# Hymba-style decoder step on one core: the last 256 tokens of the final projection with tokens on partitions, narrow step sizes, an early memory load, and the sample step among the Z thirds

## What was changed

- The step-size projection holds the high part of its weights, 16 columns of zeros and the low part side by side (48 columns), and multiplies each of `xh` and `xl` by all of them: 48 products in place of 72. The two parts are added on VectorE, after ScalarE has copied them out before the end of phase R.
- The recurrence's share of the output projection begins with two output tiles abreast in place of one, and two small TensorE jobs beside it move from places 10 and 13 to 13 and 16.
- The memory tokens get a tile of their own, loaded once the last scan step's decay products are done, not after the phase has ended.
- The first half of scan step 0 (sample tokens) is issued after the second third of the first Z projection, and its Z thirds are copied out one step later.
- The last 256 tokens are put on partitions in two blocks of 128: the activations are the stationary operand and the weights move, in groups of 384, 256 and 384 channels. The residual is added by products with the identity. Mean and variance come from VectorE's statistics instructions, and each row is normalised by two operations a group, with gain and bias spread over the partitions by a load.

```diff
 RAW, SLOTS = 3, 3
-D_BCAST, D_TURN = 10, 13
+D_BCAST, D_TURN = 13, 16
 STEPS = 2 * NC + NG
 HALVES = 2 * NC
 AHEAD = SLOTS - 1
 PARTS = 4
+M_ROOM = 48
 
...
 
-LN_COLS = ((0, 400), (400, 400), (800, 256))
+LN_COLS = ((0, 400), (400, 400))
+TAIL = 800
+TAILS = (T - TAIL) // P
+TAIL_GROUPS = ((0, 3), (3, 5), (5, 8))
 LN_W = LN_COLS[0][1]
-LN_PIECES = (2, 2, 4)
-LN_LAST = len(LN_COLS) - 1
+LN_PIECES = (2, 2)
 
...
             d_w = sb(c, "d_w", [P, NT * NH])
-            d_wh = sb(c, "d_wh", [P, NT * NH], F32R)
-            d_wl = sb(c, "d_wl", [P, NT * NH], F32R)
+            d_ws = sb(c, "d_ws", [P, NT, 48], F32R)
             r_par = sb(c, "r_par", [P, NT, 8])
...
             store_state(NB - 1)
+            sp.wait_ge(k_seg, STEPS)
+            sp.dma_start(m_raw[:], A["memT"]).then_inc(m_in, 16)
             sp.wait_ge(k_hd, 2 * NC)
             sp.dma_start(O["h_prompt"], k_h[:]).then_inc(stored, 16)
             enter_after(sp, "K")
-            sp.dma_start(m_raw, A["memT"]).then_inc(m_in, 16)
             for i in range(2):
...
                     sp.dma_start(O["y"][:, obs, c0:c0 + w], o_res[:, obs, c0:c0 + w]).then_inc(y_out, 16)
+            for r in range(TAILS):
+                for n, (a, b) in enumerate(TAIL_GROUPS):
+                    sp.wait_ge(t_y, len(TAIL_GROUPS) * r + n + 1)
+                    sp.dma_start(O["y_tail"][r, :, a * P:b * P], wraw[:, r, a * P:b * P]).then_inc(y_out, 16)
             sp.wait_ge(stored, 96)
-            sp.wait_ge(y_out, 16 * sum(LN_PIECES))
+            sp.wait_ge(y_out, 16 * (sum(LN_PIECES) + TAILS * len(TAIL_GROUPS)))
 
...
                             squares(i - 1)
-                c0, w = LN_COLS[LN_LAST]
-                pe.wait_ge(ln_acc, (NT - 1) * LN_LAST + NT - 2)
-                mm(bank[:, 6, 0:w], ones[:], o_acc[:, LN_LAST, 0:w], start=True, stop=False)
-                pe.wait_ge(out_added, 6 * NT + NT * len(LN_COLS))
-                mm(bank[:, 6, 0:w], ones[:], o_res[:, NT - 1, c0:c0 + w], start=False, stop=True).then_inc(ln_mean, 1)
-                for n, obs in ln_pieces(LN_LAST):
-                    pe.wait_ge(ln_sqd, n + 1)
-                    for ob in range(obs.start, obs.stop):
-                        last = mm(bank[:, 7, 0:w], ones[:], o_sq[:, ob, 0:w], start=ob == 0, stop=ob == NT - 1)
-                last.then_inc(ln_var, 1)
+                tiles = len(LN_COLS) * NT
+                for r in range(TAILS):
+                    tok = slice(TAIL + r * P, TAIL + r * P + P)
+                    for g, (a, b) in enumerate(TAIL_GROUPS):
+                        n = tiles + len(TAIL_GROUPS) * r + g
+                        wide = (b - a) * P
+                        out = bank[:, (n + 3) % 6, 0:wide]
+                        pe.wait_ge(out_added, 6 * NT + n - 5)
+                        if r == 0 and g == 0:
+                            pe.wait_ge(mix_lo, 3 * NT + 1)
+                            pe.wait_ge(res_in[-1], 16)
+                        for k in range(NT):
+                            wc = slice(k * P, (k + 1) * P)
+                            if b <= SLOTS:
+                                wh, wl = whi[:, a:b, wc], wlo[:, a:b, wc]
+                            else:
+                                wh, wl = o_wh[:, a - SLOTS:b - SLOTS, wc], o_wl[:, a - SLOTS:b - SLOTS, wc]
+                            mm(out, o_mh2[:, k, tok], wh, start=k == 0, stop=False, skip_group_check=True)
+                            mm(out, o_mh2[:, k, tok], wl, start=False, stop=False, skip_group_check=True)
+                            last = mm(out, ml[:, k, tok], wh, start=False, stop=k == NT - 1, skip_group_check=True)
+                            if k == 0:
+                                for ob in range(a, b):
+                                    mm(bank[:, (n + 3) % 6, (ob - a) * P:(ob - a + 1) * P], o_res[:, ob, tok], ident[:],
+                                       start=False, stop=False, skip_group_check=True)
+                            if k == 4 and r == 1 and g == 0:
+                                squares(len(LN_COLS) - 1)
+                        last.then_inc(t_ready, 1)
+                        if r == 0 and g == 0:
+                            sums(len(LN_COLS) - 1)
 
...
             pe.wait_ge(rg_tanh, 6 * (NT - 1) + 4)
-            project(J_DT, d_wh, d_wl, NH, lambda c: None)
+            for c in range(3):
+                for k in range(NT):
+                    for x in (xh, xl):
+                        last = mm(bank[0:48, 3 * (J_DT % 2) + c, 0:CW], d_ws[:, k, :], x[:, k, CW * c:CW * c + CW],
+                                  start=k == 0 and x is xh, stop=k == NT - 1 and x is xl)
+                last.then_inc(proj_ready, 1)
             leave_phase(pe)
...
                 pe.wait_ge(*((proj_evac, 3 * NT + c + 1) if ob else (gate_used, 3 * (NT - 1) + c + 1)))
-            out_project(0, U_ORG, 1, after_recurrence, ssd_prelude)
+            out_project(0, U_ORG, 2, after_recurrence, ssd_prelude)
             leave_phase(pe)
 
 
             project_all(J_XBC, U_XBC, XBC, proj_evac, 3 * (NT + 1), "O0", lambda b: bank_added(0, b))
             leave_phase(pe)
-            project_unit(J_Z, U_Z, lambda c: pe.wait_ge(proj_evac, 3 * (NT + 1) + 3 * (XBC - 2) + c + 1))
 
...
                     pe.wait_ge(k_yd, e)
+                else:
+                    pe.wait_ge(z0_evac, 3)
                 if e >= 2:
...
 
-            for e in range(STEPS):
+            project_unit(J_Z, U_Z, lambda c: pe.wait_ge(proj_evac, 3 * (NT + 1) + 3 * (XBC - 2) + c + 1),
+                         lambda i: before_scan(0) if i == 2 * NT - 1 else None)
+            for e in range(1, STEPS):
                 before_scan(e)
-                if e:
-                    finish_step(e - 1)
+                finish_step(e - 1)
             finish_step(STEPS - 1)
...
             act.wait_ge(dw_in, 96)
-            fn(d_wh[:], d_w[:], ACT.Copy).then_inc(d_hi, 1)
+            dw = d_w[:].rearrange("p (k h) -> p k h", h=NH)
+            own.did(fn(d_ws[:, :, NH:2 * NH], dw, ACT.Copy, scale=0.0))
+            fn(d_ws[:, :, 0:NH], dw, ACT.Copy).then_inc(d_hi, 1)
             softplus_exp(0, r_tmp[:, 1, :])
...
                 fn(r_xpad[:, cols], r_t[:, cols], ACT.Sqrt, scale=-0.25).then_inc(rg_root, 1)
+            act.wait_ge(dw_in, 96)
+            act.wait_ge(const_set, 3)
+            for c in range(3):
+                act.wait_ge(proj_ready, 3 * J_DT + c + 1)
+                fn(d_raw[0:NH, CW * c:CW * c + CW], bank[0:NH, 3 * (J_DT % 2) + c, 0:CW], ACT.Copy)
+                fn(d_raw[32:48, CW * c:CW * c + CW], bank[32:48, 3 * (J_DT % 2) + c, 0:CW], ACT.Copy).then_inc(proj_evac, 1)
             end_phase(act, "R")
...
                     act.wait_ge(d_zero, 1)
-                    act.wait_ge(dw_in, 96)
-                    for c in range(3):
-                        act.wait_ge(proj_ready, 3 * J_DT + c + 1)
-                        fn(d_ts[0:NH, CW * c:CW * c + CW], bank[0:NH, 3 * (J_DT % 2) + c, 0:CW], ACT.Identity,
-                           bias=d_hp[:, 0:1]).then_inc(proj_evac, 1)
+                    own.did(fn(d_ts[0:NH, :], d_raw[0:NH, :], ACT.Identity, bias=d_hp[:, 0:1]))
+                    fn(d_lw[:], d_raw[32:48, :], ACT.Copy).then_inc(d_exp, 1)
                 if q == 0:
...
                         fn(m_h[:, h:h + 4, :], m_raw[:, h:h + 4, :], ACT.Copy).then_inc(m_hid, 1)
+                if k == 1:
+                    act.wait_ge(m_lod, 2)
                 if k == NT - 1:
...
             act.dma_start(o_ln[:], A["ln"]).then_inc(ln_in, 16)
+            act.dma_start(t_gb[:].rearrange("p a b -> p (a b)"),
+                          A["ln_rows"].rearrange("a b -> (a b)").partition_broadcast(P)).then_inc(ln_in, 16)
 
             for i, (c0, w) in enumerate(LN_COLS):
                 act.dma_start(o_res[:, :, c0:c0 + w], scratch[:, :, c0:c0 + w]).then_inc(res_in[i], 16)
+            act.dma_start(o_res[:, :, TAIL:T], scratch[:, :, TAIL:T]).then_inc(res_in[-1], 16)
             hi_units(UNITS)
+            def tail_deviation(r):
+
+                act.wait_ge(t_var, r + 1)
+                fn(t_mv[:, r, 1:2], t_mv[:, r, 1:2], ACT.Sqrt, scale=1.0, bias=eps[:, 0:1]).then_inc(t_std, 1)
+
             for i, (c0, w) in enumerate(LN_COLS):
...
                     fn(o_sq[:, obs, 0:w], o_res[:, obs, c0:c0 + w], ACT.Square).then_inc(ln_sqd, 1)
+                if i == len(LN_COLS) - 1:
+                    tail_deviation(0)
                 act.wait_ge(ln_var, i + 1)
                 fn(o_dev[:, 0:w], bank[:, 7, 0:w], ACT.Sqrt, scale=1.0 / D, bias=eps[:, 0:1]).then_inc(ln_std, 1)
-                act.wait_ge(ln_in, 16)
+                act.wait_ge(ln_in, 32)
                 for n, obs in ln_pieces(i):
+                    if n == sum(LN_PIECES) - 1:
+                        tail_deviation(1)
                     act.wait_ge(ln_norm, n + 1)
...
             dve.wait_ge(d_hi, 1)
```

(105 more changed lines are left out.)

## What the kernel has to compute

```python
proj = xf @ w_in
rg_x, rg_gate, ssd_xbc, ssd_z, ssd_dt, xa_q, xa_gate = jnp.split(proj, offs, axis=-1)
...
dt = jax.nn.softplus(ssd_dt + ssd_dt_bias)          # step sizes: 16 heads
a = -jnp.exp(ssd_a_log)
s_y, ssd_h_last = _ssd_chunked(s_x, dt, a, s_b, s_c, ssd_h0)
s_y = s_y + ssd_d[:, None] * s_x
s_y = s_y.reshape(bsz, seqlen, D_SSD) * jax.nn.silu(ssd_z)
...
mk = (memf @ w_mem_k).reshape(bp, N_MEM, MEM_HEADS, MEM_HEAD_DIM)
mv = (memf @ w_mem_v).reshape(bp, N_MEM, MEM_HEADS, MEM_HEAD_DIM)
...
mix = jnp.concatenate([rg_out, ssd_out, xa_out], axis=-1) @ w_out
res = DEEPNORM_ALPHA * xf + mix
mu = jnp.mean(res, axis=-1, keepdims=True)
var = jnp.mean(jnp.square(res - mu), axis=-1, keepdims=True)
y = (res - mu) * lax.rsqrt(var + LN_EPS) * ln_g + ln_b
```

## Where the time went without the edit

| | before |
|---|---|
| median of 3 runs | 1212.53 us (1210.88 to 1212.89) |
| profiled execution, its time | 1211.07 us |
| its span | 1209.1 us |
| TensorE (PE) busy | 1176.1 us, 97% |
| VectorE (DVE) busy | 579.3 us, 48% |
| ScalarE (ACT) busy | 439.1 us, 36% |
| GpSimd (POOL) busy | 347.7 us, 29% |
| chain that ended last | PE 86%, DVE 5%, ACT 4%, issue 2%, POOL 2%, DMA 1% |

### One profiled run, no edit

One profiled execution on the slowest core, in us unless ns is written; L12 is line 12 of the kernel. 1 busy time (PEld: TensorE's weight loads), 2 busy tenths in 40 slices (PEclk: granted clock), 3 DMA queues, 4 the chain that ended last, 5 costly groups with the idle time before them and its releaser, 6 DMA issues.

```text
span 1209.1 us, 17868 instructions
## 1 busy us (share of the span) xinstructions
PE 1176.1 (97%) x7561; PEld 1106.3 (91%) x7561; DVE 579.3 (48%) x755; ACT 439.1 (36%) x719; POOL 347.7 (29%) x221
## 2 busy tenths in 40 slices
PE   7999999999999999999989999999999999999996
PEld 7999999799999999777789999999998889999995
DVE  6766666662156776667441566111003442444256
ACT  6556655542033222544352543111223332232124
POOL 1111211122121221577565551312210002124432
PEclk9999999999999999899999999999999999999998
DMA  7111110154321101121323324634101331435112
GB/s 272 57 40 44 46 51 18 33 169 132 118 81 36 53 18 41 42 99 71 128 99 105 109 81 161 201 103 175 42 12 38 130 145 60 152 140 173 41 55 89
DMA packets 43726, 110.71 MB, mean 92 GB/s; under 512 B 5584, under 2 KB 26208, under 8 KB 41216
## 3 DMA queue, kind: packets, MB, share of 16 engines
q1 hardware_dynamic: 26560, 87.93, 20.6%
q10 hardware_dynamic: 17088, 21.64, 5.9%
HBM read 89.32 MB, written 20.24 MB: 91 GB/s over the span
## 4 chain that ended last, share of the span: by engine, by line
PE 86%; DVE 5%; ACT 4%; issue 2%; POOL 2%; DMA 1%; ACTq 0%; POOLq 0%; DVEq 0%
PE bank L667 25%; PE bank L669 25%; PE bank L668 24%; PE bank L827 2%; PE bank L1049 2%; PE bank L1060 2%; POOL mix L618 2%; ACT k_sk L1329 1%; ACT k_L L1338 1%; DVE k_EA L1762 1%; DVE k_EA L1760 1%; PE bank L1037 1%; PE bank L1072 1%; ACT o_res L1498 1%; PE bank L1093 1%
## 5 line engine op out<-in xcount | busy, mean ns | idle before, releaser
L571 POOL TENSOR_TENSOR wlo<-wraw,whi 128x1024 fp32r<-128x1024 f32 x84 | 211.9, 2527 | 716.8 <-ACT whi L1141 716.8
L667 PE MATMUL bank<-xh,whi 128*128 128x352 f32 x1248 | 407.2, 326 | 10.6 <-DVE wlo L1558 8.4
L669 PE MATMUL bank<-xh,wlo 128*128 128x352 f32 x1248 | 401.4, 322 | 0.0
L668 PE MATMUL bank<-xl,whi 128*128 128x352 f32 x1248 | 401.3, 322 | 0.0
L667 PEld LDWEIGHTS bank<-xh,whi 128*128 128x128 f32 x1248 | 235.1, 188 | 16.8 <-DVE wlo L1558 8.4
L668 PEld LDWEIGHTS bank<-xl,whi 128*128 128x128 f32 x1248 | 235.5, 189 | 0.9
L669 PEld LDWEIGHTS bank<-xh,wlo 128*128 128x128 f32 x1248 | 235.0, 188 | 0.0
L667 PE MATMUL bank<-o_mh,whi 128*128 128x352 f32 (+2 forms) x456 | 148.5, 326 | 1.4 <-ACT z_ss L1362 0.7
L669 PE MATMUL bank<-o_mh,wlo 128*128 128x352 f32 (+2 forms) x456 | 147.6, 324 | 0.0
L668 PE MATMUL bank<-ml,whi 128*128 128x352 f32 (+2 forms) x456 | 147.0, 322 | 0.0
L1141 ACT ACTIVATE whi<-wraw 128x1024 fp32r<-128x1024 f32 x87 | 91.9, 1059 | 137.5 <-DVE o_part L1574 105.0
(11 more groups left out here) (277 smaller groups left out, 1713.8 us busy)
## 6 DMA issues: line engine op xcount, KB each, us to landing
wraw<-in_w_stream SPq DMA_DIRECT2D x92, 512.0 KB, 3.3
partial<-o_part ACTq DMA_DIRECT2D x48, 176.0 KB, 1.8
b_kv<-in_cache_k SPq DMA_DIRECT2D x8, 1024.0 KB, 4.9
b_kv<-in_cache_v SPq DMA_DIRECT2D x8, 1024.0 KB, 5.1
mix<-in_xT SPq DMA_DIRECT2D x8, 528.0 KB, 7.6
o_part<-in_xT ACTq DMA_DIRECT2D x24, 176.0 KB, 2.6
o_part<-partial ACTq DMA_DIRECT2D x24, 176.0 KB, 2.9
wraw<-in_h0T SPq DMA_DIRECT2D x8, 512.0 KB, 3.2
```

The costliest lines, as they stand in the source:

```text
L571: nc.gpsimd.tensor_tensor(lo_of(n), wraw[:, n % RAW, :], hi_of(n).bitcast(F32), ALU.subtract).then_inc(lo_done, 1)
L667: mm(out, lh, rh, start=first, stop=False)
L668: mm(out, lh, rl, start=False, stop=False)
L669: return mm(out, ll, rh, start=False, stop=last)
```

## Expected

The prediction took TensorE to bound the kernel nearly everywhere. Its four terms, 4.0 + 3.6 + 1.4 + 4.9 = 13.9 us less, gave 1198.6 us, with a range of 1193 to 1205 us.

## Measured

Faster: a run takes 0.79% less time than it did.

The changed kernel takes 1202.35 us (median of 4 runs, 1199.85 to 1205.6) against 1212.32 us (median of 4): a ratio of 0.9921, with a 95% interval of 0.9895 to 0.9947. The forecast was 1198.6 us, in a range of 1193 to 1205 us. The profiled execution is the slowest of the four, 1205.6 us with a span of 1203.8 us.

What follows compares the result with a forecast made beforehand.

Steps and rivals of the forecast that it cites:

- three terms in the middle: Narrower step-size projection, memory projection's idle time and sample step among the Z thirds, all on TensorE's own path: 9 us together.
- fourth term: Last 256 tokens: less work behind TensorE's last product, the end at 1204.2 us instead of 1209.1, 4.9 us less.
- narrow step sizes: Step-size projection: 48 instead of 72 streamed products of 352 columns; the 24 that go are worth 4.0 us.
- memory load: Memory projection: its 3.6 us of idle should vanish, since the load no longer starts at the phase's end.
- sample step among the Z thirds: Sample step issued among the Z thirds should hide most of the 1.4 us in front of the transposes.
- 22.5 + 3.5 + 1.4: Last 256 tokens: streamed columns 22.5 us, 16 identity products 3.5, sums and squares 1.4; products end near 1196.4 us.
- statistics to last row: Behind the last product: statistics, root and six half-microsecond row operations take some 5 us.
- VectorE kept up: Before the end, VectorE must carry the preceding tokens' normalising, its 2.67 us reciprocal included; counted as just fitting.
- the store 2.7 us: Kernel's end: the store after the last row operations takes 2.7 us, ending at 1204.2 us.
- feared way to slower: First phase's later ScalarE end starves TensorE's weight ring some 10 us, VectorE's queue eats the end's gain: 1216 us; slower 0.03.

## Afterwards

### Why the prediction was right in time, and where its sum was wrong

The main cause of the measured gain (1212.3 to 1202.35 us) is work and waiting taken off TensorE in the middle of the kernel, not the new end. With 72 step-size products instead of 48 and all else changed, the kernel took 1207.95 us, 5.6 us more; with the memory loaded late again, 1205.45 us, 3.1 us more in the median, with runs that overlap; with the old end and the rest of the change, 1202.45 us, the same. So the forecast's three terms in the middle, 9.0 us together, measured 9.6 us (from 1212.05 us, the kernel before as it ran beside the one with the old end, to 1202.45), and its fourth term, 4.9 us for the new end, measured nothing. The time fell inside the forecast range because the middle was sized right as a whole; the missing fourth term is most of what it lies above the forecast.

- **The narrow step sizes were forecast at 4.0 us**, by the pace of a typical stage. The stage went from 12.0 to 8.1 us. Right: 16 or 48 columns of weights cost the same 166 to 169 ns a product, so the time went with the count of products. That putting the 24 products back cost 5.6 us, 1.7 more than they take, is not settled.
- **The memory load was forecast at 3.6 us**, the idle time before the memory products. That idle time is gone; undoing the load alone cost 3.1 us. Right. Not counted was the clock: before, the idle time was followed by 3.4 us at 1.2 instead of 2.4 GHz, by estimate 1.7 us lost, and that was gone too in the profile after. With the late load alone the clock stayed up, so this part is not shown to be the load's doing.
- **The sample step among the Z thirds was forecast at 1.4 us.** The forecast took the 1.4 us of waits before the transposes all for the sample steps'. Only 0.4 us of them stood there, and those went; the other 0.9 us stand between two of the prompt's steps, and 0.9 to 1.5 us stood there in all six profiles with the new order. The stretch from the output projection's first product to the first of the prompt's steps is shorter by 0.9 to 1.1 us in all six profiles. The sample step was not tried apart from the two tiles abreast, which lie in the same stretch, so how this gain divides is not shown.
- **The new end was forecast at 4.9 us and gave nothing measurable.** (The terms as written add up to 1204.1 us, not 1204.2, which changes nothing.) The steps of work were sized well: from the last added tile of the ordinary blocks (1165.6 us) to the last product took 27.4 us, as forecast (22.5 + 3.5 + 1.4), and statistics to last row 4.9 us where 5 were said. VectorE kept up, as the forecast had counted on: before its last statistics it sat idle 0.9 us until TensorE's product was done. Two things went wrong. The step "the store 2.7 us" failed: 5.9 us passed from the last row to the end of the span, since the last 256 tokens' six stores stand in a queue behind a store that waits until 1196.9 us for ScalarE to finish the tokens before them. With the first block's stores moved ahead it was 4.5 us. So only 1.8 us were won from the first sums over channels (products with the matrix of ones) to the end of the span: 72.8 us became 71.0, and 71.0 us stood in all four profiles with the new end and its stores in this order.
- **The second: the sum left out what the new end loads.** Gain and bias spread over the partitions are 1 MB, issued by ScalarE ahead of the residual's loads and of the rounding of the last weights. ScalarE came 2.5 us later to that rounding (7.58 us idle before it instead of 5.06), GpSimd later to the low parts, TensorE waited 2.4 us for one, and in the profiled run then spent 3.4 us at half its clock. The stretch from the first product with the last weights to the first sums took 30.4 us instead of 26.3 before the change. With the load issued behind the rounding the wait vanished and the kernel took 1199.32 us (1197.64 to 1199.61), 3.0 us less. That this is only 0.7 us from the forecast is partly luck: the forecast was of a kernel without this cost, but it also left out the 3.2 us by which the stores took longer (5.9 instead of 2.7 us), which this kernel still pays.
- **The feared way to slower did not come.** ScalarE now ends the first phase behind the step-size products, yet TensorE's idle times in the profile after show no wait at the start of the output projection behind it (last step-size product to 234.3 us, next product at 234.5). Whether the two output tiles abreast are what covers it was not tried.

### What to carry to other kernels

A new tile's load has two prices, its bytes and its place in the issuing engine's order: an engine that must still prepare operands for the bottleneck should do so before it issues transfers that may hold it. When the end of a kernel is shortened, look at the queue of stores too, because one that goes out in program order makes ready data wait behind data that is not. And a bottleneck engine's time is cut by fewer streamed products, so an operand that fills only a few columns is worth packing with its other parts.

### What the runs showed of the hardware that was not expected

Short waits can cost twice. After 2.4 us of waiting in 4 us (TensorE busy 1.64 of 4.00 us) the granted clock was 0.50 for 3.4 us, in which 12 products ran, where 24 ran in 4 us without the wait; in two other profiles a wait of 2.2 or 2.3 us at the same place left the clock at 1.00. The mean granted clock differs between executions of one kernel too: those of the changed kernel lie between 1199.85 us at 0.996 and 1205.6 us at 0.990. Which waits the clock fell behind in the executions that were not profiled is not known.

The issue of a transfer is not always short: the third residual load held ScalarE for 4.68 us, and for 2.65 us once a 1 MB load was no longer ahead of it, while the 1 MB load itself took 0.46 us to issue.
